# Differential attention: context and image units in turn, an image unit's six transposes in one row

**Profiler page.** How to read it: one execution, slowest core, us unless ns; L and a number is a source line. 1 busy time by engine, 2 the same in 40 slices (tenths; PEclk the granted TensorE clock), 3 DMA queues, 4 the chain that set the end, 5 groups by cost and what they waited for, 6 DMA issues and landing times. The chain is left out here.

```text
span 2893.8 us, 57258 instructions
## 1 busy us (share of the span) xinstructions
PE 2750.9 (95%) x23728; PEld 2066.7 (71%) x23728; DVE 1581.3 (55%) x2898; ACT 961.2 (33%) x2229; POOL 757.7 (26%) x957
## 2 busy tenths in 40 slices
PE   6989999999999999989999989999999798999999
PEld 4968788786746888744788857547888576458884
DVE  4656866764427746522752357239833674266662
ACT  2012323224422236632111248321212675122660
POOL 3312223120024500012322124126531232245000
PEclk8999999999999999999999999999999899999999
DMA  6230100112431121112111171031111311122100
GB/s 233 79 124 31 42 18 3 48 35 88 147 116 43 59 102 60 60 58 103 48 40 59 59 259 33 3 108 59 44 48 57 129 59 59 66 72 88 74 2 29
DMA packets 108419, 205.86 MB, mean 71 GB/s; under 512 B 21923, under 2 KB 26162, under 8 KB 107648
## 3 DMA queue, kind: packets, MB, share of 16 engines
q1 hardware_dynamic: 107888, 201.30, 19.9%
q0 software_dynamic: 272, 0.89, 0.1%
HBM read 186.85 MB, written 15.54 MB: 70 GB/s over the span
## 5 line engine op out<-in xcount | busy, mean ns | idle before, releaser
L712 PE MATMUL psum<-weights,h_t 128*128 128x256 f32 x1488 | 354.0, 381 | 5.5 <-ACT p_u_u L801 5.5
L712 PEld LDWEIGHTS psum<-weights,h_t 128*128 128x128 f32 x1488 | 280.1, 191 | 44.8 <-ACT p_u_u L801 6.7
L1965 PE MATMUL psum<-weights,q_l 128*128 128x512 f32 x576 | 249.7, 592 | 0.0
L1390 DVE TENSOR_REDUCE neg_max<-psum 128x1 f32<-128x768 f32 (+1 forms) x192 | 164.6, 864 | 73.0 <-PE psum L1262 52.9
L1965 PEld LDWEIGHTS psum<-weights,q_l 128*128 128x128 f32 x576 | 108.3, 190 | 130.6 <-issue 130.6
L712 PE MATMUL psum<-z_l,x_tiles 128*128 128x256 f32 x816 | 192.8, 379 | 0.5 <-POOL z_l L925 0.5
L712 PEld LDWEIGHTS psum<-z_l,x_tiles 128*128 128x128 f32 x816 | 155.0, 190 | 21.9 <-issue 0.9
L812 ACT ACTIVATE early_work<-psum 128x512 f32<-128x512 f32 (+1 forms) x80 | 45.0, 565 | 378.0 <-DVE psum L1083 249.7
L1355 ACT ACTIVATE prob<-psum,neg_max 128x768 f32<-128x768 f32 (+1 forms) x160 | 130.8, 819 | 13.7 <-DVE neg_max L1390 9.5
L1442 POOL TENSOR_TENSOR z_l<-z_l,inv_total 128x128 f32<-128x128 f32 x80 | 32.0, 401 | 385.2 <-DVE inv_total L1401 329.6
L2066 DVE TENSOR_TENSOR delta<-psum,gate 128x512 f32<-128x512 f32 x44 | 30.4, 691 | 175.9 <-PE psum L1965 175.9
(11 more groups left out here) (441 smaller groups left out, 6107.5 us busy)
## 6 DMA issues: line engine op xcount, KB each, us to landing
weights<-in_ada_w_dram SPq DMA_DIRECT2D x30, 2048.0 KB, 8.0
weights<-in_a_w_in_dram SPq DMA_DIRECT2D x10, 2048.0 KB, 7.9
weights<-in_b_w_in_dram SPq DMA_DIRECT2D x8, 2048.0 KB, 7.9
weights<-in_c_w_in_dram SPq DMA_DIRECT2D x8, 2048.0 KB, 7.7
weights<-in_w_in_dram SPq DMA_DIRECT2D x6, 2048.0 KB, 8.2
x_aside<-x_tiles SPq DMA_DIRECT2D x24, 512.0 KB, 2.6
x_tiles<-x_aside SPq DMA_DIRECT2D x4, 3072.0 KB, 14.9
weights<-in_a_w_out_dram SPq DMA_DIRECT2D x4, 2048.0 KB, 7.9
```

Source lines behind the costliest of these rows:

```text
L712: last = pe.matmul(dst, lhs[:, k, :], rhs[k // 2][:, k % 2, :], start=k == 0, stop=k == KH - 1)
L1390: last = dve.tensor_reduce(neg_max[:, i % 4, m:m + 1], score(i, m, 0, keys), AX, ALU.max, negate=True)
L1965: last = pe.matmul(pr.bank(4 + u % 4), m_t[:, k, P * t:P * t + P], w[:, k, :], start=(k == 0), stop=(k == KT - 1))
```

**Starting point.**

| what | value |
|---|---|
| time, median of 3 runs | 2889.64 us |
| the profiled execution: its time, its span | 2895.54 us, 2893.8 us |
| busy over the whole span: PE, DVE, ACT, POOL | 95%, 55%, 33%, 26% |
| first scores of the stage, first scores of an image unit | 2243.81 us, 2286.72 us |
| last exp of the stage | 2420.3 us |
| scores of one context unit to those of the next, in a step without modulation rows | 2263.84 to 2266.33 us: 2.49 us |
| PE busy, 2263 to 2267 us (context units) | 2.45 of 4.00 us |
| PE busy, 2340 to 2360 us (image units) | 18.54 of 20.00 us |
| granted clock, 2247 to 2259 us | 0.50 |
| granted clock, 2259 to 2263, 2279 to 2283 us | 0.59, 0.57 |
| granted clock, 2300 to 2425 us | 1.00 |

**Task.**

```python
def diff_attention(q, k, v, lam):
    scale = HEAD_DIM ** -0.5

    def block(j, qb):
        logits = jnp.einsum("bqhmd,bkhmd->bhmqk", qb, k).astype(jnp.float32) * scale
        p = jax.nn.softmax(logits, axis=-1)
        a = (p[:, :, 0] - lam * p[:, :, 1]).astype(v.dtype)
        return jnp.einsum("bhqk,bkhd->bqhd", a, v)
...
    def finish(o, n):
        return (rms_norm_2(o, subln_g) * (1.0 - lambda_init)).reshape(b, n, MIX_WIDTH)

    o = finish(diff_attention(q, jnp.concatenate([kc, k], axis=1),
                              jnp.concatenate([vc, v], axis=1), lam), s)
    oc = finish(diff_attention(qc, kc, vc, lam), n_ctx) if need_ctx else None
```

**Modification.** Context and image units now take turns (context, image, context, image, ...) for the first 32 units; the 16 image units that are left follow. An image unit's six transposes are issued in one row before the product of unit i-1. The last two go into columns 256 to 511 of the second bank of the score slot of unit i+1's second map, which its scores leave unused; they wait until both exps of unit i+1 are done. ScalarE makes both copies before the first exp of unit i+2. The bookkeeping of the squares, sums and roots goes by tile (six places instead of two), and GpSimd's work on a finished tile follows the order in which tiles are finished.

```diff
@@ -3569,17 +3569,16 @@
 def diff_units(q_t, k_t, v_s):
 
 
-    units = []
-    for queries in (range(XT, NT), range(XT)):
-        keys = range(NT) if queries[0] < XT else range(XT, NT)
+    def of(queries, keys):
         kc = slice(P * keys[0], P * (keys[-1] + 1))
-        for t in queries:
-            for h in range(8):
-                units.append(dict(tile=t, head=h, keys=P * len(keys),
-                                  q=[q_t[64 * m:64 * m + 64, h, P * t:P * t + P] for m in range(2)],
-                                  k=[k_t[64 * m:64 * m + 64, h, kc] for m in range(2)],
-                                  v=[v_s[:, k, P * h:P * h + P] for k in keys]))
-    return units
+        return [dict(tile=t, head=h, keys=P * len(keys),
+                     q=[q_t[64 * m:64 * m + 64, h, P * t:P * t + P] for m in range(2)],
+                     k=[k_t[64 * m:64 * m + 64, h, kc] for m in range(2)],
+                     v=[v_s[:, k, P * h:P * h + P] for k in keys]) for t in queries for h in range(8)]
+
+    context, image = of(range(XT, NT), range(XT, NT)), of(range(XT), range(NT))
+    in_turn = [u for both in zip(context, image) for u in both]
+    return in_turn + image[len(context):]
 
 
 def diff_attention_stage(pr, layer, units, o_s, z_s, m_t):
@@ -3600,7 +3599,8 @@
         "sub_squared", "sub_summed", "sub_rooted", "sub_gated", "sub_chained", "sub_pool_chained", "sub_loaded"))
     gated, gated_v, turned, moved = (pr.counter(s) for s in ("out_gated", "out_moved_v", "out_turned", "out_moved_a"))
     n = len(units)
-    order = [u["tile"] for u in units if u["head"] == 0]
+    order = [u["tile"] for u in units if u["head"] == 7]
+    half_ends = [i for i, u in enumerate(units) if u["head"] % 4 == 3]
...
-        return i // 4 if 0 <= i < n and i % 4 == 3 else None
+        return half_ends.index(i) if i in half_ends else None
+
+    def half_of(x):
+
+        return units[half_ends[x]]["tile"], units[half_ends[x]]["head"] // 4
+
+    sum_at, tile_at = {}, {}
+    for x in range(len(half_ends)):
+        t, second = half_of(x)
+        sum_at[x] = x + 1 + 2 * len(tile_at)
+        if second:
+            tile_at[t] = sum_at[x] + 2
 
     def summed_at(x):
 
-        return summed.at(4 * (x // 2) + 1 + x % 2)
+        return summed.at(sum_at[x])
 
...
+        def turned_ps(i, g):
+
+            if g:
+                return pr.bank(2 * ((2 * i + 3) % 3) + 1)[:, 2 * P:4 * P]
+            return TURN
 
         def product_ps(j):
 
@@ -3671,6 +3688,8 @@
                 for m in range(2):
                     if 2 * i + m >= 3:
                         pe.wait_ge(*exped.at(2 * i + m - 2))
+                if i >= 3 and parts(i - 3) > 1:
+                    pe.wait_ge(*emptied.at(fills["probs", i - 3, 1]))
                 for a in range(0, keys, 256):
                     for m in range(2):
                         last = pe.matmul(score(i, m, a, a + 256), units[i]["q"][m], units[i]["k"][m][:, a:a + 256],
@@ -3678,16 +3697,20 @@
                         if a + 256 == keys:
                             last.then_inc(*scored.tick())
 
-            def do_turn(i, g):
-                if g == 0:
-                    pe.wait_ge(*combined.at(i + 1))
-                at = fills["probs", i, g]
-                if at > 1:
-                    pe.wait_ge(*emptied.at(at - 1))
-                for kt in range(4 * g, min(4 * g + 4, kts(i))):
-                    last = pe.transpose(TURN[:, P * (kt - 4 * g):P * (kt - 4 * g) + P],
-                                        prob[:, i % 3, P * kt:P * kt + P], pr.eye[:, :])
-                last.then_inc(*filled.tick())
+            def do_turn(i):
+                pe.wait_ge(*combined.at(i + 1))
+                for g in range(parts(i)):
+                    if g:
+                        pe.wait_ge(*exped.at(min(2 * i + 4, 2 * n)))
+                    else:
+                        before = [at for what, at in fills.items()
+                                  if at < fills["probs", i, 0] and (what[0] != "probs" or what[2] == 0)]
+                        if before:
+                            pe.wait_ge(*emptied.at(max(before)))
+                    for x, kt in enumerate(range(4 * g, min(4 * g + 4, kts(i)))):
+                        last = pe.transpose(turned_ps(i, g)[:, P * x:P * x + P], prob[:, i % 3, P * kt:P * kt + P],
+                                            pr.eye[:, :])
+                    last.then_inc(*filled.tick())
 
...
                 if i + 2 < n:
                     do_score(i + 2)
                 if here:
-                    do_turn(i, 0)
+                    do_turn(i)
                 if i >= 1:
                     do_mix(i - 1)
-                if here and parts(i) > 1:
-                    do_turn(i, 1)
                 if i in mod_rows_at:
...
-                act.activation(prob_t[:, i % 2, a:b, :], TURN[:, 0:P * (b - a)].rearrange("p (x q) -> p x q", q=P),
+                act.activation(prob_t[:, i % 2, a:b, :], turned_ps(i, g)[:, 0:P * (b - a)].rearrange("p (x q) -> p x q", q=P),
                                ACT.Copy).then_inc(*emptied.tick())
...
                 if 0 <= i + 1 < n:
                     do_exp(i + 1, 1)
-                if here:
-                    take_turned(i, 0)
+                for g in range(parts(i) if here else 0):
+                    take_turned(i, g)
                 if i + 2 < n:
                     do_exp(i + 2, 0)
-                if here and parts(i) > 1:
-                    take_turned(i, 1)
...
+            ends = [half_ends[x] for x in range(len(half_ends)) if half_of(x)[1]]
+            j, step = 0, 0
             for i in range(n):
                 do_ratio(i)
-                j, step = divmod(i - 11, 8)
-                if j >= 0 and step == 0:
-                    root_of(j)
-                if j >= 0 and step in (1, 2):
-                    scale(j, 4 * step - 4, 4 * step)
-                if j >= 0 and step in (3, 4):
-                    product(j, 4 * step - 12, 4 * step - 8)
-            j = len(order) - 1
+                left = 5 if i == n - 1 else 1
+                while left and j < len(order) - 1 and i >= ends[j] + 4:
+                    if step == 0:
+                        root_of(j)
+                    elif step <= 2:
+                        scale(j, 4 * step - 4, 4 * step)
+                    else:
+                        product(j, 4 * step - 12, 4 * step - 8)
+                    j, step, left = j + step // 4, (step + 1) % 5, left - 1
```

More of the change, by code:

```diff
@@ L3646, in diff_attention_stage @@
         gain = local("subln_gain", [P, 1])
-        sums = local("sums", [P, 2, 8])
-        keep = local("in_range", [P, 2, 8])
+        sums = local("sums", [P, NT, 8])
+        keep = local("in_range", [P, NT, 8])
         half = local("minus_half", [P, 8])
-        root = local("root", [P, 2, 8])
+        root = local("root", [P, NT, 8])
         def score(i, m, a=0, b=TOK):
@@ L3761, in take_out @@
                         act.wait_ge(*summed_at(x - 1))
-                    act.activation(square[:, :], o_s[:, order[x // 2], WCOLS * (x % 2):WCOLS * (x % 2) + WCOLS],
+                    t, second = half_of(x)
+                    act.activation(square[:, :], o_s[:, t, WCOLS * second:WCOLS * second + WCOLS],
                                    ACT.Square, scale=down).then_inc(*squared.tick())
@@ L3810, in sum_squares @@
             def sum_squares(x):
-                j, at = x // 2, 4 * (x % 2)
+                t, second = half_of(x)
+                at = 4 * second
                 dve.wait_ge(*squared.at(x + 1))
-                if j >= 2:
-                    dve.wait_ge(*rooted.at(2 * j - 2))
-                dve.reduce_sum(sums[:, j % 2, at:at + 4], square[:, :].rearrange("p (h f) -> p h f", h=4), AX)\
+                dve.reduce_sum(sums[:, t, at:at + 4], square[:, :].rearrange("p (h f) -> p h f", h=4), AX)\
                     .then_inc(*summed.tick())
-                if at:
-                    dve.wait_ge(*summed.at(4 * j + 2))
-                    dve.tensor_scalar(keep[:, j % 2, :], sums[:, j % 2, :], 2.0 ** 48, down, ALU.is_lt, ALU.mult)\
+                if second:
+                    dve.wait_ge(*summed.at(tile_at[t] - 2))
+                    dve.tensor_scalar(keep[:, t, :], sums[:, t, :], 2.0 ** 48, down, ALU.is_lt, ALU.mult)\
                         .then_inc(*summed.tick())
-                    dve.wait_ge(*summed.at(4 * j + 3))
-                    dve.tensor_scalar(sums[:, j % 2, :], sums[:, j % 2, :], 1.0 / P, EPS * down * down, ALU.mult,
+                    dve.wait_ge(*summed.at(tile_at[t] - 1))
+                    dve.tensor_scalar(sums[:, t, :], sums[:, t, :], 1.0 / P, EPS * down * down, ALU.mult,
                                       ALU.add).then_inc(*summed.tick())
@@ L3844, in _ @@
             o, z = by_head(o_s, order[j], 0, 5), by_head(z_s, order[j], 0, 5)
-            dve.tensor_tensor(o, o, wide(root[:, j % 2, 0:5], 2, P), ALU.mult).then_inc(*combined.tick())
```

(21 more changed lines are left out.)

**After the run.** The kernel needs nearly the same time, 0.37% more.

The changed kernel takes 2902.94 us, the median of 8 runs (2895.01 to 2909.45), against 2889.73 us before (8 runs, 2886.4 to 2896.6). The ratio is 1.0037 with a 95% interval of 1.0027 to 1.0047, so the change costs 8 to 14 us.

A forecast was written before the change was run, and what follows sets the result against it. The prediction took image units to be bound by a ring of 3.81 us, not by TensorE's total; losses of 4.5, 4 and 3 us less about 1 back made 10.5 us slower, 2900 us, range 2891 to 2908.

The forecast's parts named there:

- The bound: Differential attention stage: image units are bound by a chain of dependent operations, 3.81 us per unit, not by TensorE's total.
- the sum of 10.5 us: Whole kernel: losses of 4.5, 4 and 3 us, less about 1 us back, make it 10.5 us slower.
- An image unit alone is bound by a ring, not by TensorE: Image units in differential attention: exp, scores, transposes, copy, next exp take 3.81 us; the copy put ahead makes 4.09.
- This makes the lone image units 4.5 us slower: The 16 image units left after the turns: the copy ahead of the exp costs 0.28 us each, 4.5 us.
- A pair costs 6.55 us, 4 us more in 16 pairs: Context and image units in turn: 6.55 us against 2.49 plus 3.81 before, 0.25 more each, 4 us in 16 pairs.
- The half clock at the start falls on image units, 3 us lost: Stage start: granted clock 0.50 for some 16 us now hits image units, which fill TensorE; 3 us lost, by estimate.
- Modulation rows lie with shorter steps, 1 us back: Differential attention stage: the modulation rows fall in shorter steps, which gives about 1 us back.
- The strongest way to the other side, pairs at TensorE's own pace: Pairs overlap, about 5.2 us instead of 6.3; net gain 13 us, 2877 us; chance of faster 0.10.

The follow-up runs named there:

- the second set of runs: The changed kernel itself, unaltered, timed again on one chip against the kernel before: 2898.57 us (6 runs), ratio 1.0031 (1.0017 to 1.0044).

**Why the prediction was right, and where its terms were not.**

I forecast 2900 us; the kernel took 2902.9, inside the range of 2891 to 2908, and slower as forecast. The bound was named rightly, the sum of 10.5 us was near the measured loss, but its terms were not: they erred both ways, so that the number came out near is in part luck. The main cause of the measured loss is that context and image units take turns. With the units back in the old order and the row of six transposes kept, the kernel took 2890.5 us, as before (2890.9 on that chip), and the stage 174.4 us instead of 180.9; with the turns kept and the row undone it took 2902.3. Of the 7.0 us that the stage grew, 6.5 belong to the turns, and 3.3 of these to one wait: ScalarE's square of a finished half tile waiting for VectorE's sum of the half before. With a second buffer for the squares the kernel took 2893.2 us. Below, a step is the time from one unit's first exp to the next one's, and the rule is its length where nothing else falls in it.

- **An image unit alone is bound by a ring, not by TensorE: right.** The ring of exp, scores, transposes, copy and the next exp was 3.82 us and became 4.04, against 4.09 forecast. The second copy, now ahead of the exp, added 0.26 us to its leg against 0.28 forecast.
- **This makes the lone image units 4.5 us slower: wrong.** The last 15 steps went from 63.9 to 64.3 us. The price of a plain step was right; the step that failed was to take every step for a plain one. Before, each fourth step held a square between the two exps and took 4.33 us, and steps with modulation rows took 6.08. In the longer ring the square fits into ScalarE's slack (4.04) and the rows cost less (5.50). In the old unit order the row costs 0.5 us over the whole stage, in the timed runs nothing (1.0, 0.9991 to 1.0009).
- **A pair costs 6.55 us, 4 us more in 16 pairs: right in kind, too large.** It was 6.38 against 6.31, about 1 us in all. The second exp began 1.13 us after the first and not 1.36, since the operation behind an exp starts 0.88 us after it when it is the store of the output. That the pair gains nothing was rightly read: the image unit's second exp, the reciprocal and the context maximum follow one another, so the context step beside an image unit is longer (2.69 us for 2.49), and this eats what the image step gives (3.69 for 3.82).
- **The half clock at the start falls on image units, 3 us lost: right in kind, too large, and cancelled.** The first five context steps before took 15.6 us where 12.4 is the rule, the first two pairs after 16.0 where 12.8 is the rule: both lose about 3.2 us, but not to the same thing. Before, 1.7 us of it was TensorE waiting for a combination whose ratio stood, on GpSimd, behind the DMA load of the norm's gain; after, that wait is hidden behind the first image unit's maxima. So, by estimate, the half clock cost 1.5 us before and 3.3 after (an image unit's scores took 2.93 us for 1.57, twice), 1.8 more, and the hidden wait gave 1.7 back. The low clock ended sooner than before: at 2255 us instead of 2262, after TensorE had been busy without a break from 2250.9 to 2254.9. The Trainium skill, "TensorE: Matmul & The Clock Gate", Part 1, says that the throttled state is the default and that activity releases it; the trace agrees.
- **Modulation rows lie with shorter steps, 1 us back: wrong.** Added up over their five steps, the rows cost 8.4 us after and 7.7 before. In the lone image steps they became cheaper (2.9 us for 4.5), but among the turns dearer (5.6 for 3.2), since beside context units they had cost little: three context steps around them took 2.10, 3.75 and 2.09 us, only 0.5 more than the rule.
- **Not in the sum at all: the square's wait.** In turns, a context half and an image half end in successive steps, and one buffer serves both. The four waits add 5.5 us of idle time on ScalarE, 3.3 us of it on the ring. This term, which the forecast left out, stood in for what the others had too large.
- **The strongest way to the other side, pairs at TensorE's own pace: did not come.** The forecast put that pace at about 5.2 us a pair; the busy shares before give 5.1. In the second trace of the changed kernel TensorE was busy for 82.5 of the 104 us from 2254 to 2358; the ring ended last.

The row's second home (the free columns of a score bank, where the last two transposes go) has a price that the diff shows: the scores three units later wait for its copy. The Trainium skill, "PSUM — Partial Sum Buffer", "PSUM bank collisions raise a hardware error", says that TensorE and ScalarE must not touch one bank in the same 32 partitions at the same time, even in different columns. No run here tried it without that wait; what the trace shows is that a copy made ahead of the exp ends before the next scores begin (2402.86 us, with the next scores one ring of 4.04 us after 2399.79, at 2403.83), so that this wait costs nothing there.

What stays open: the traces account for 7.0 us, the timed runs for 10.7 (7.8 to 13.6) and, in the second set of runs, 9.0 (4.9 to 12.7). Some of the excess may be chance, but the first interval leaves 7.0 out. Both traced executions of the changed kernel took 2898.8 us, 4 less than the median of the first set, so what the slower ones did was not seen; a clock that falls in some executions would show in the same way, but among pairs it was seen only in the kernel with the turns and without the row. And of the 6.5 us of the turns only the square's wait, 3.3 us, was isolated by a run. The rest is read from the steps of the traces, with the row in both orders: an ordinary pair in turn is shorter than its two units apart (6.38 us for 2.49 + 4.04, 2.4 us less in 16 pairs); modulation rows cost 1.86 us in each of three steps in turn, against 0.5, 0.2 and 1.45 in the old order (3.4 us more); and the first square of two costs 0.67 us, three times, against nothing (2.0 us more). So the turns lose by the work that comes once in a few units, and not by the pair itself.

**What to carry to other kernels.**

Interleaving light and heavy units gains only if their paths run side by side; where, as here, the next unit's maximum stands in program order behind work that waits for the unit before, a pair costs about the sum of both. Before changing a unit's order, list the work that comes once in a few units (squares, sums, rows for another layer) and its buffers: a buffer that was free for four steps may be wanted in the next one. And price a longer ring by all its steps, since the slack that it opens takes up work that was on the path before.

**What the hardware did that I had not expected.**

- In the kernel with the turns alone (each image unit's transposes in two parts, as before) the granted clock fell to 0.57 over 2283 to 2287 us after TensorE had been busy for 2.39 of the 4 us before, and the step took 4.65 us for 3.39; two more such steps followed, 4.80 and 4.78 us, with 0.80 and 0.77 over 2311.5 to 2315.5 and 2315.5 to 2319.5 us, and 0.70 and 0.85 over 2343 to 2347 and 2347 to 2350.5 us. With the row, pairs with nearly the same spacing (6.38 and 6.35 us) kept 0.99 from 2254 to 2358 us. What tells the two apart was not tried.
- VectorE's combination of 128x768 took 1.77 and 2.00 us beside GpSimd operations of 128x512 and 1.01 without; the one of 128x256 before the change 0.97 to 1.46 beside such operations and 0.48 without.
- In the kernel with two buffers for the squares the clock was at 1.00 from 2243.5 to 2245.5 us, some 5 us after the stage's first exp, where both traces of the changed kernel had 0.50; that moved the stage by 1.1 us. The Trainium skill, "TensorE: Matmul & The Clock Gate", Part 1, says that the place of the change to full clock varies from run to run by about 0.5 us either way; here the clock was full for over 2 us where the two other traces had half, so these runs differed by more.
